# A two-layer hybrid decoder step: the mixer's prologue in slots of the in projection

## The edit

The edits belong together; their parts are:

1. **Tiles by branch.** The in projection takes C's four tiles first, then A's four, then q, k, v. It is written out tile by tile (`in_projection`) and no longer looped.
2. **Slots.** After each tile TensorE and ACT do a part of the prologue (`beside`, `beside_act`). The a/b product is now `WABP` (a and b padded to 32 columns) against 128 token columns, four row blocks at a time, with one transposing matmul behind it. The sums of squares of q and k are made with 288 columns per matmul and then transposed.
3. **DVE's order:** C's convolution and gates, its recurrence, A's GLU and taps with C's norm in between, then q, k, v, with A's norm in between. Values of A and C stay in `XA` and `XL`, where the out projection reads them (`mixed`).
4. **Sample taps on Pool.** `conv` on DVE does prompt columns only; Pool does each sample tap as a product and an addition. ACT and TensorE wait for both (`conv_s`).
5. **Gating tiles** go to `PB[3]`, `PB[4]` between the chunk preparations; their silu, and the tanh and gelu of the gates, are taken while ACT copies or beside the inversion.
6. **Groups:** 12 in layer 0's in projection and 8 in layer 1's, none in the prologue.
7. **The fill** in 60 pieces of 512 KB behind the weight loads of the dense stage.

```diff
+ADA_POS = ((0, 1, 3, 5, 6, 8, 10, 11, 13, 15, 16, 18), (0, 2, 5, 7, 10, 12, 15, 17))
+TILES = tuple(range(LRU_X, QKV)) + tuple(range(LRU_X)) + tuple(range(QKV, M_IN))
...
+            def in_projection(l):
...
+                for p in range(M_CONV):
+                    wait_landed(pe, f0, p, 0)
+                    if t0 + p >= 2:
+                        wait_free(p % 2, (t0 + p) // 2)
+                    tile_mms(slot_of(f0, p), p % 2)
+                    if pending is not None:
+                        ada_turn(...)
+                    if p in ADA_POS[l]:
+                        wait_ada(pe, g)
+                        ada_mms(pe, 0, ROW[0])
+                    beside(pe, l, p)
...
+        def beside(pe, l, p):
+            if p == 0:                       # a/b product, 32 + 8 matmuls
+            if p == 1:                       # its transposition
+            if 2 <= p < 6:                   # gate products of C, one pair per slot
+            if p == 6:                       # cumulative gates
+            if p == 10:                      # sums of C's norm
+            if p in (15, 16):                # sums of A's layer norm
+                for c in range(2):
+                    if p == 15:
+                        pe.wait_ge(S["yc_sqrt"], 2 * (l + 1))
+                        pe.wait_ge(S["conv_a"], 2 * l + c + 1)
+                        pe.wait_ge(S["conv_s"], 16 * l + 2 + c + 1)
+                        src = XA[:, c, :]
+                    else:
+                        pe.wait_ge(S["ln_sub"], 2 * (l + 1))
+                        pe.wait_ge(S["ln_sq"], 2 * l + c + 1)
+            if p == 17: ... if p == 18: ... if p == 19: ...   # sums of squares of q and k
...
+            def silu_of(i):
+                act.wait_ge(S["conv_q"], 12 * l + i + 1)
+                act.wait_ge(S["conv_s"], 16 * l + 4 + i + 1)
+                fn(QC[:, i, :], QC[:, i, :], ACT.Silu).then_inc(S["q_silu"], 1)
+            if p == 15:
+                for i in range(3):
+                    silu_of(i)
+                for c in range(2):
+                    act.wait_ge(S["ln_sub"], 2 * l + c + 1)
+                    fn(SQ[:, c, :], XA[:, c, :], ACT.Square).then_inc(S["ln_sq"], 1)
...
                     else:
                         a = dve.scalar_tensor_tensor(dst[:, 0:TP], src[:, k:k + TP], wk_, dst[:, 0:TP], ALU.mult, ALU.add)
-                        then(a)
-                        a = dve.scalar_tensor_tensor(pv_s(dst[:, TP:T]), smp, wk_, pv_s(dst[:, TP:T]), ALU.mult, ALU.add)
...
+                def conv(dst, src, width, w, bias):          # on Pool
+                    d = pv_s(dst[:, TP:T])
+                    for k in range(width):
+                        if k == 0 and bias is not None:
+                            a = pool.tensor_scalar(d, tap(k), w[:, k:k + 1], bias, ALU.mult, ALU.add)
+                        elif k == 0:
+                            a = pool.tensor_scalar(d, tap(k), w[:, k:k + 1], None, ALU.mult)
+                        else:
+                            then(pool.tensor_scalar(pv_s(TMP[:, 0, :]), tap(k), w[:, k:k + 1], None, ALU.mult))
+                            a = pool.tensor_tensor(d, d, pv_s(TMP[:, 0, :]), ALU.add)
+                        if k < width - 1:
+                            then(a)
+                    a.then_inc(S["conv_s"], 1)
+                    pool.wait_ge(S["conv_s"], done[0])
...
-            for n in GROUPS[0]:
+            for i, n in enumerate(GROUPS[0]):
                 decays_and_k(n)
+                z_tile(i)
                 kk_and_v(n)
                 kq(n)
+            z_tile(3)
...
                             fill3(src, w, g, g - 2 if g > 2 else None)
+                            dram, a = (xs_d, ys_d)[g % 2], g // 2
+                            sp.dma_start(dram[a * P:(a + 1) * P, :], CO[:, 0:D]).then_inc(S["xs_filled"], 16)
```

More of the change, by code:

```diff
@@ L200, in build @@
         ROW = [PB[7 - b][:, 0:P] for b in range(2)]
-        MID_ROW = [PB[2 - 2 * b][:, 0:P] for b in range(2)]
+        ZB = PB[3], PB[4]
         PM, PS = [PB[0], PB[2]], [PB[1], PB[3]]
@@ L359, in _ @@
                 ada_load(AG * ADA0[l], 0, ADA0[l] - (1 if l == 0 else 0))
[L360 to L377, removed]
+                g = ADA0[l] + 1
+                for p in range(M_CONV):
+                    w_load(io["w_in"][l, TILES[p + RING]], f0, p + RING, f0 + p + 1)
+                    if p in ADA_POS[l][:-1]:
+                        ada_load(AG * g, 0, g)
+                        g += 1
                 stream(lambda j, s: io["w_out"][l, j * 4 + s], FILL["out", l], KD, 4)
@@ L452, in ada_turn @@
             pe.matmul(PB[4][:, col].rearrange("p (q c) -> p q c", q=AG), MROW[:, b, :], quads, start=True, stop=True).then_inc(S["mod_pe"], 1)
-        def mixer_pe(pe, l, z_tile, out_begun):
+        gates_out = PB[6][:, HN:HN + 72]
+        sums_out = PB[5][:, HN:HN + 2 * NCH * H]
+        first_of = ident.rearrange("p (q c) -> p c q", q=AG)[:, 0, :]
+        def beside(pe, l, p):
             mm = pe.matmul
[L458 to L488, removed]
-                for c in range(2):
-                    if r == 0:
@@ new lines, in beside @@
+            if p == 0:
+                pe.wait_ge(S["ab_rows"], 2 * l + 1)
+                for k in range(KD):
+                    for n in range(4):
+                        mm(PB[5][n * Q:(n + 1) * Q, 0:P], WABP[:, k, :], hT[:, k, n * P:(n + 1) * P], start=(k == 0), stop=(k == KD - 1),
+                           skip_group_check=True, tile_position=(0, n * Q))
+                for k in range(KD):
+                    end = mm(PB[5][0:Q, P:P + TS], WABP[:, k, :], hT[:, k, TP:T], start=(k == 0), stop=(k == KD - 1), skip_group_check=True, tile_position=(0, 0))
+                end.then_inc(S["ab_pe"], 1)
@@ L510, in mixer_pe @@
[L510 to L529, removed]
+            def squares_summed(i):
+                pe.wait_ge(S["l2_sq"], 4 * l + 2 * i + 1)
+                for bank, half in ((PB[5], slice(0, HN)), (PB[6], slice(HN, T))):
+                    for hh in range(H):
+                        end = mm(bank[hh * Q:(hh + 1) * Q, 0:HN], ONES[:, 0:Q], LSQ[:, hh, half], start=True, stop=True,
+                                 skip_group_check=True, tile_position=(0, hh * Q))
+                end.then_inc(S["l2_pe"], 1)
@@ L543, in decays_and_k, with mixer_pe @@
+        def mixer_pe(pe, l, z_tile, out_begun):
+            mm = pe.matmul
+            for b in range(2):
+                pe.wait_ge(free_m[b], TILE["z", l] // 2)
+                pe.wait_ge(free_s[b], TILE["z", l] // 2)
+            pe.wait_ge(S["small_exp2"], 6 * (l + 1))
+            pe.wait_ge(S["q_silu"], 12 * l + 2 * H)
             def decays_and_k(n):
@@ L1000, in out_part @@
                     w = ring[:, slot_of(FILL["out", l], s), k * P:(k + 1) * P]
[L1001 to L1010 removed]
+                    mm(PM[s][:, 0:HN], w, mixed(k)[:, 0:HN], start=(k == OTHER[0]), stop=(k == DELTA[-1]))
@@ L1011, in rnd, with out_projection @@
+            def out_projection(l):
+                f0, t0 = FILL["out", l], TILE["out", l]
+                for s in range(2):
+                    out_part(l, s, DELTA).then_inc(S["w_used"], 1)
+                for s in range(2, 4):
+                    wait_landed(pe, f0, s, 0)
+                    wait_free(s % 2, (t0 + s) // 2)
+                    tile_mms(slot_of(f0, s), s % 2, mixed)
+                with pe.Fori(1, KD // 4) as j:
                     for s in range(4):
                         wait_landed(pe, f0, s, j)
-                        if not (peeled and t0 + s < 2):
-                            wait_free(s % 2, j * 2 + (t0 + s) // 2)
@@ L1023, in gemm @@
-                if t0 == 0:
-                    rnd(0, True)
-                if stage == "out":
-                    for s in range(2):
-                        out_part(l, s, DELTA).then_inc(S["w_used"], 1)
-                    for s in range(2, 4):
-                        wait_landed(pe, f0, s, 0)
-                        wait_free(s % 2, (t0 + s) // 2)
-                        tile_mms(slot_of(f0, s), s % 2)
-                with pe.Fori(1 if t0 == 0 or stage == "out" else 0, nt // 4) as j:
-                    rnd(j, False)
+                        wait_free(s % 2, j * 2 + (t0 + s) // 2)
@@ new lines, in rows @@
+            def rows(i):
+                act.wait_ge(S["l2_pe"], 4 * l + 2 * i + 1)
+                fn(SQ[:, i, 0:HN], PB[5][:, 0:HN], ACT.Copy)
+                fn(SQ[:, i, HN:T], PB[6][:, 0:HN], ACT.Copy).then_inc(S["l2_sq"], 1)
+            if p == 15:
+                for i in range(3):
+                    silu_of(i)
+                for c in range(2):
+                    act.wait_ge(S["ln_sub"], 2 * l + c + 1)
+                    fn(SQ[:, c, :], XA[:, c, :], ACT.Square).then_inc(S["ln_sq"], 1)
@@ new lines, in beside_act @@
+            if p == 16:
+                act.wait_ge(S["ln_sum"], 2 * l + 2)
+                act.wait_ge(S["yc_ready"], 2 * (l + 1))
```

(11 more changed lines are left out.)

499 lines of the change are left out of this document (265 added, 234 removed).

## The computation

```python
mod = (silu(c) @ w_ada[l] + b_ada[l])            # 6 x 1024 columns per group
h = rmsnorm(x, norm1) * (1 + sc1) + sh1
a_val, a_gate, qkv, z, b_raw, a_raw, lru_x, lru_g = split(h @ w_in[l])
# A: convolution module
u = causal_dwconv(a_val * sigmoid(a_gate), s_conv_a, conv_a_w)      # 31 taps
y_a = silu(layernorm(u + conv_a_b, ln_a_g, ln_a_b))
# B: gated DeltaNet
q, k, v = split(silu(causal_dwconv(qkv, s_qkv, conv_qkv_w)))        # 4 taps
q, k = l2norm(q) * dk ** -0.5, l2norm(k)
o, new_delta = gated_delta_chunked(q, k, v, g(a_raw), sigmoid(b_raw), s_delta)
y_b = rmsnorm(o, gdn_norm) * silu(z)
# C: RG-LRU
xc = causal_dwconv(lru_x, s_conv_lru, conv_lru_w)                    # 4 taps
y_c = rmsnorm(rg_lru(xc + conv_lru_b, s_lru, ...) * gelu(lru_g), lru_norm)
x = x + g1 * (concat([y_a, y_b, y_c]) @ w_out[l])
h = rmsnorm(x, norm2) * (1 + sc2) + sh2
x = x + g2 * (dense SwiGLU if l == 0 else top-2-of-8 experts)(h)
```

## Baseline

| | |
|---|---|
| runs | 2210.66 us median (2210.04 to 2212.44) |
| profiled execution | 2208.94 us, its span 2206.7 us |
| TensorE | 1955.1 us busy, 89% of the span |
| DVE | 995.3 us, 45% |
| ACT | 690.8 us, 31% |
| Pool | 130.0 us, 6% |
| mean granted TensorE clock | 0.906 |
| chain that ended last | TensorE 84%, DVE 6%, ACT 3%, issue 3%, DMA 2%, Pool 1% |

### Profiler output for the unedited kernel

The page is one execution under the profiler, slowest core; times in us unless marked ns, Lnnn a source line. Parts: engine busy times, 40 slices in busy tenths (PEclk is TensorE's granted clock), DMA queues, the critical chain, the costliest instruction groups (busy, mean ns, idle before and its releaser), DMA issues.

```text
span 2206.7 us, 40967 instructions
## 1 busy us (share of the span) xinstructions
PE 1955.1 (89%) x16296; PEld 1706.3 (77%) x16296; DVE 995.3 (45%) x1902; ACT 690.8 (31%) x1426; POOL 130.0 (6%) x202
## 2 busy tenths in 40 slices
PE   4999985789799999997999878996499999999993
PEld 3777774687699999996778666874389989989782
DVE  3297353341433323332696643413362844727534
ACT  2111334330422112212102343303352644626432
POOL 1000001110000000001000011100100000000001
PEclk8999886769899999998999967697699999999995
DMA  8455269202222222222431200010767859769673
GB/s 300 163 177 175 105 248 419 98 3 81 77 83 91 85 68 86 91 72 96 148 132 63 77 2 3 36 48 1 271 203 245 306 181 327 270 229 325 189 253 129
DMA packets 87083, 328.45 MB, mean 149 GB/s; under 512 B 9666, under 2 KB 10274, under 8 KB 85634
## 3 DMA queue, kind: packets, MB, share of 16 engines
q1 hardware_dynamic: 78850, 295.17, 38.6%
q0 software_dynamic: 5120, 20.43, 2.5%
q10 hardware_dynamic: 2944, 10.49, 1.4%
HBM read 276.59 MB, written 49.46 MB: 148 GB/s over the span
## 4 chain that ended last, share of the span: by engine, by line
PE 84%; DVE 6%; ACT 3%; issue 3%; DMA 2%; POOL 1%; SPq 0%; ACTq 0%; DVEq 0%; POOLq 0%
PE PB L987 10%; PE PB L988 10%; PE PB L804 9%; PE PB L806 9%; PE PB L805 9%; PE PB L942 7%; PE PB L939 6%; PE PB L940 3%; PE PB L445 2%; PE PB L533 1%; PE PB L681 1%; PE PB L1055 1%; PE PB L980 1%; PE PB L697 1%; PE PB L981 1%
## 5 line engine op out<-in xcount | busy, mean ns | idle before, releaser
L987 PE MATMUL PB<-hT,ring 128*128 128x288 f32 x960 | 318.0, 413 | 19.3 <-DVE hT L2105 12.2
L988 PE MATMUL PB<-hT,ring 128*128 128x288 f32 x960 | 313.3, 408 | 0.0
L987 PEld LDWEIGHTS PB<-hT,ring 128*128 128x128 f32 x960 | 181.7, 192 | 71.0 <-issue 16.3
L804 PE MATMUL PB<-HH,VH 128*128 128x288 f32 x704 | 209.6, 298 | 17.6 <-DVE HL L1859 15.9
L988 PEld LDWEIGHTS PB<-hT,ring 128*128 128x128 f32 x960 | 184.2, 192 | 51.6
L939 PE MATMUL PB<-XX,UH 128*128 128x512 f32 (+3 forms) x704 | 211.7, 368 | 1.5 <-DVEq L1951 1.5
L805 PE MATMUL PB<-HL,VH 128*128 128x288 f32 x704 | 208.7, 296 | 0.0
L806 PE MATMUL PB<-HH,VL 128*128 128x288 f32 x704 | 208.0, 295 | 0.0
L940 PE MATMUL PB<-XX,UL 128*128 128x256 f32 (+3 forms) x704 | 180.8, 257 | 0.0
L804 PEld LDWEIGHTS PB<-HH,VH 128*128 128x128 f32 x704 | 133.0, 189 | 18.2 <-issue 18.2
L939 PEld LDWEIGHTS PB<-XX,UH 128*128 128x128 f32 x704 | 132.1, 188 | 11.9 <-DVEq L1951 1.7
(11 more groups left out here) (459 smaller groups left out, 3516.7 us busy)
## 6 DMA issues: line engine op xcount, KB each, us to landing
SS<-in_w_ada SPq DMA_DIRECT2D x88, 512.0 KB, 5.6
ring<-in_moe_gu SPq DMA_DIRECT2D x88, 512.0 KB, 4.5
RX<-in_moe_gu SPq DMA_DIRECT2D x88, 512.0 KB, 4.7
ring<-in_w_in SPq DMA_DIRECT2D x48, 512.0 KB, 3.4
ring<-in_ffn_gu SPq DMA_DIRECT2D x46, 512.0 KB, 3.3
RX<-in_moe_dn SPq DMA_DIRECT2D x44, 512.0 KB, 4.3
ring<-in_moe_dn SPq DMA_DIRECT2D x44, 512.0 KB, 4.4
moe_in<-CO SPq DMA_DIRECT2D x1, 15360.0 KB, 50.2
```

The costliest lines, as they stand in the source:

```text
L804: pe.matmul(out, a[0], b[0], start=first, stop=False)
L987: mm(PM[b][:, 0:HN], w, hT[:, k, 0:HN], start=(k == 0), stop=(k == KD - 1))
L988: end = mm(PS[b][:, 0:HN], w, hT[:, k, HN:T], start=(k == 0), stop=(k == KD - 1))
```

## On the chip

The edit saved 1.6% of the run time.

The changed kernel takes **2175.64 us** (median of 4 runs, 2172.99 to 2181.16) against 2211.55 us for the kernel before beside it (2210.04 to 2216.70): ratio 0.9837, 95% interval 0.9811 to 0.9863. That is 1.6% faster and 7.6 us above the 2168 us of the forecast. The profiled execution took 2172.99 us with a span of 2171.2 us (before: span 2206.7).

A forecast was written before the change was run, and what follows sets the result against it. The prediction took TensorE to bound the in projection. Gains of 22.7 (layer 0), 2.6 (layer 1) and 16 (fill) sum to 41.3 us; 2208.94 less that is 2167.6, say 2168 us, range 2105 to 2215.

The forecast's parts named there:

- DVE's tap without its sample half: Convolution tap on DVE for the prompt columns only: 0.79 us, where a tap with samples cost 1.11 us.
- Pool beside DVE: Sample taps: one Pool instruction per DVE tap, 0.82 us for each, bounds 0.79 and 1.05.
- Pool alone: A Pool sample instruction while DVE is idle: 0.40 us, bounds 0.26 and 0.55.
- The rival in which both stop each other: Pool and DVE: 1.05 us per contended operation, 0.55 alone; 2255 us in all; slower than before has chance 0.14.
- Layer 0: In projection, prologue and chunk preparations: inversion starts at 338 instead of 360.6 us, 22.7 us gained.
- slot 15: TensorE's prologue work behind in-projection tile 15: waits for Pool's samples, 16 us in layer 0, 20 in layer 1.
- the second slot: TensorE's prologue work behind tile 16 of the in projection: a wait of 11 us.
- the preparations: Chunk preparation with four gating tiles between: 13.9 us of TensorE work plus 31 us of tiles, 45 us.
- Step 4: Layer 0 after branch A: Pool's remaining samples, then DMA issues, a copy and first diagonal (3.3 us); chunk 0 at 293.
- Layer 1: Same steps from 1031 us: inversion starts at 1310.0 instead of 1312.6 us, 2.6 us gained.
- the three further turns: Layer 1's eight modulation-weight products with turning, for five before: 7 us that come out of a wait, costing nothing.
- The fill: Layer 0's inversion, starved by 15 MB fills: 16 us gained with small pieces, bounds 0 and 17.6; dense-stage cost 0.

The follow-up runs named there:

- pool_pairs: The changed kernel with Pool's sample taps on two row blocks per instruction, so half as many instructions for branch A: 2118.90 us (0.9568).
- a_on_dve: The changed kernel with branch A's sample taps back on DVE, those of q/k/v staying on Pool: 2145.36 us (0.9696).
- pieces_alone: The kernel before with only the fill changed, to 60 pieces beside the dense stage's loads: 2197.94 us (0.9929).
- fill_two: The changed kernel with the fill put back to two 15 MB transfers behind the last load of layer 0's in projection: 2190.48 us (0.9896).
- pairs_diag: pool_pairs with Pool's first diagonal moved ahead of the q/k/v samples: 2104.23 us (0.9514).

## Afterwards

### Why the prediction came out right

**Prices.** DVE's tap without its sample half: 0.79 forecast, 753 ns and a start-to-start of 0.78 measured. Pool beside DVE: 0.82 forecast, 0.79 measured, right in its rule (one instruction per DVE tap) too. Pool alone: 0.40 forecast, 0.47 measured, inside the bounds. The Trainium skill, SBUF — State Buffer, "Who interferes with whom", has a DVE instruction with two SBUF inputs and a GpSimd one that reads SBUF exclude each other for the whole instruction. In the changed kernel the trace agrees for one side alone: a Pool product goes from 0.44 to 0.83 us, but a DVE tap is 753 ns, as in the earlier trace rows. Elsewhere DVE is held up a little too: 800 ns beside 128 elements in pool_pairs, and 806 beside 64 in a_on_dve, where taps of 512 and 64 columns take turns. The DVE instruction of the earlier trace rows has one SBUF input, so the prediction was wrong to count it as agreeing with this rule. The rival in which both stop each other asked for 1.05 us per contended operation; in none of these kernels does a pair come near it, so it is refuted in size, though not in kind.

**Layer 0.** Convolution A started at 147.3 (147.7 forecast), slot 15 waited 13.6 us for Pool (16), the second slot 7.5 (11), chunk 0 started at 293.8 (293), the preparations took 46.7 us (45), the inversion began at 340.5 (338). The gain of 22.7 came out as 18.8: the in projection and prologue were 2.1 us longer from their own start, the preparations 1.7. Step 4 had the end of the samples right (289.4 us forecast, 289.6 measured) and the DMA issues and diagonal behind it nearly so (3.3 forecast, 3.9 measured).

**Layer 1.** 2.6 us of gain were forecast, 3.1 of loss measured. Chunk 0 started 237.8 us behind the in projection's start, where the forecast has 234, and the preparations again take 1.7 us more. That the three further turns come out of a wait is borne out by slot 15, which waited 18.1 us (20).

**The fill.** 16 us forecast, 17.7 in the trace, 14.8 and 15.1 by the experiments. Its pieces cost the dense stage nothing, as forecast.

**The sum** 41.3 against 35.5 us: the two layers 3.9 and 5.7 short, the fill 1.7 over, layer 1's inversion 3.7 longer for which the sum had nothing, and 5.8 gained where it had nothing either. That last one is no effect of the change that I could show (85.5 to 91.6 us among the kernels for the same work). Without it the span would have shrunk by 29.7 us: that the sum came out 5.8 us off and not 11.6 is luck. The longer inversion of layer 1 is in every kernel with the changed in projection (37.4 to 39.6 us) but those where the tiles stand ahead (36.2 and 37.0 us), and 36.5 in pieces_alone. Its waits that end on nothing shown are 6.6 and 4.1 us, before 5.0 and 2.1. They too end 1.3 to 1.6 us after a packet of the instruction queue has landed; why they grew stays open.

**What the prediction didn't ask.** It priced the samples on Pool as one part of a sum and never set them against the same change without them. By its own prices it could have: 62 sample taps of 0.32 us on DVE are 20 us and end branch A at 221.5 us, before Pool's 229.6, and it takes 122 of Pool's 230 instructions off the path. The samples' move alone loses 28 us; the forecast was near because the loss was in it, not because it was seen.

### What to carry to other kernels

Before work is moved to an engine that is slower per instruction, count instructions, not elements: beside a busy DVE each small Pool instruction took one DVE tap, so widening them (two row blocks at once) halved their count and turned a loss of 28 us into a gain of 29. Price each part of a change against the change without it. Look at what stands ahead of a late instruction on its own queue: one diagonal moved up in Pool's order gave 15 us where Pool was late, and nothing where DVE was.

### What the runs showed of the hardware

- A Pool product or sum beside DVE taps of 512 columns comes once per tap (0.79 us from start to start at 64 elements, 0.84 at 128); alone at 64 it is 0.47 us. DVE's tap of 512 columns, 752 ns alone, stays at 753 beside 64 elements in the changed kernel and is 800 beside 128 (pool_pairs), but it is 806 beside 64 when taps of 64 columns stand between (a_on_dve).
- Small matmuls run faster than their instructions come. In the inversion of layer 1 of the kernel before, with 1105 matmul records in 34.8 us and a DMA share of 0.02, eight 16 KB packets arrive in the instruction queue, and TensorE stops six times on nothing shown, for up to 2.1 us. Beside a transfer that fills the DMA engines (fill_two) a stop is up to 5.1 us long. The stops end 1.3 to 1.6 us after a packet has landed.
- The mean granted clock of the in projection is lower where TensorE waits more in it: 0.99 with 2.6 us idle (pairs_diag, layer 0), 0.94 and 0.92 with 31.5 and 38 us idle (changed kernel, layers 0 and 1).
